# Moving four z tiles by one place and building four power matrices ahead of the loads, in an 8-core SSM and attention layer

## The chip, the cores and the metric
The kernel runs on all 8 cores of one Trainium2 chip. Each core takes one batch entry (of four) and one half of the sequence of 8192 tokens; no core waits for another. The time is the device time of the slowest core, in microseconds (us). A core has five engines that run side by side: TensorE (PE, with the weight load PEld), VectorE (DVE), ScalarE (ACT), GpSimd (POOL) and SyncE (SP), and 16 DMA engines, which the queues of SP and POOL feed here.

## The reference
One layer of a hybrid encoder, cut to what the change touches:

```
hn = rms_norm(h, norm_pre)
u_s, z_s, q, k, v, z_n = split(hn @ w_in)
# S5, both directions, 32 groups x 16 channels, 64 complex states
abar = exp(dt * a);  h_t = abar * h_(t-1) + bbar @ u_t
y_s  = u * D + Re(c @ h_forward) + Re(c @ h_backward)
y_s  = gelu(y_s); y_s *= sigmoid(y_s @ w_glu + b_glu); y_s *= silu(z_s)
y_n  = neighbourhood_attention(q, k, v) * silu(z_n)
h = h + rms_norm(concat(y_s, y_n) @ w_out, norm_post)
h = h + sigmoid(h @ w_gate) * rms_norm(p @ w_ple, ple_norm)
```

A core gives out only its own half of the tokens, but the recurrence needs u of the whole sequence. So u_s is computed for all 16 tiles of 512 tokens, and z_s only for the core's own tiles 8 to 15.

## The kernel before
The program has four phases with a barrier between them; the change touches the first two.

**Phase one, u's stage (phase_a, lines 144 to 599).** It goes through 16 places n = 0 to 15, and the list ORDER says which tile stands at each: 0, 8, 1, 9, 2, 10, ..., 7, 15. At a place TensorE sums the squares (L348, 8 matmuls) and makes u in four groups of 8 matmuls; where the tile is the core's own (t >= 8) it makes z in four more (L358). VectorE scales each group out of PSUM (L535 for u, L545 for z); ScalarE makes the scales (L309, L316) and the squares of the next tile (L290). PSUM's banks 2 to 7 are a ring of six that these groups and the "steps" share.

Between the tiles the recurrence's kernels are made in eight steps p: VectorE makes three products for each (L247 twice and L489), by the table `plan`, which hangs them behind the u groups of places 1 to 11; TensorE turns them into kernels (L371, L378, L388) behind places 2, 4, 5, 7, 8, 9, 10, 11 (`step_after`), and ScalarE and VectorE take them out (L326, L332, L501, L509). `plan` and `step_after` go by place, not by tile. The parameters come from two long chains on VectorE: tables, and factor_tables, once for each direction. scale_weights (L406) multiplies the norm's gain into w_in: u's 512 columns first, z_s's 512 later. GpSimd loads tile n's x when place n-3 has been multiplied (L261), and copies a row of scales for tiles from 7 on (L282).

SP stores u in DRAM when four tiles of a half are there (L562, four stores of 512 KB): behind tiles 3, 7, 11 and 15. The buffer ut holds four tiles of each half, so tile 4 may be written only when the store behind tile 3 has landed, and tile 12 only when the one behind tile 11 has (`d_ut[qt // 2].wait(e, 3)`, ahead of L535).

**Phase two, the states (phase_states, lines 620 to 970).** For each of 32 groups g, TensorE multiplies u by B (L818), VectorE or ScalarE copies the result (L939, L855), and TensorE multiplies it by powers of A (L837), two matrices of seven powers per group. GpSimd builds these (build_powers, L614, one instruction for the matrix b = 2g + d) into four buffers; from b = 4 on it waits until the matrix four before has been used. GpSimd also issues the loads of w_in's k, v, q and z_n columns (L703, L714) and of x (L691). From g = 8 on each g also carries one projection (L801, L805), taken out by VectorE (L930) or ScalarE, with row scales that SP loads (L767). VectorE scales the columns of k and v at g = 6 and 7, and those of q and z_n at g = 16 and 17 (L910).

Of the kernel before, what the change touches and what calls it, by code (L numbers as in the profile page):

```python
# [143 lines left out]
def phase_a(c, BT, CfS, sc, AA, AB, identM, II):  # L144
# [5 lines left out]
    nc, dr, B = c.nc, c.dr, c.banks  # L150
    lo, hi = slice(0, 64), slice(64, 128)
    with ExitStack() as st:
# [42 lines left out]
                          for i in range(4)]  # L195


        ORDER = [t for i in range(8) for t in (i, 8 + i)]
        own = [t >= 8 for t in ORDER]
        n_own = [sum(own[:i]) for i in range(17)]  # L200

# [50 lines left out]
        def pool_prog(q):  # L252
            e = c.pool.on(q)
            q.memset(eps[:], EPS).then_inc(s_const, 1)
            q.memset(ones[:], 1.0).then_inc(s_const, 1)
            q.memset(npi[:], -3.141592653589793).then_inc(s_const, 1)
            for n in range(16):
                if n >= 3:
                    B.wait_full(e, last_of(n - 3))
                for kt in range(8):  # L260
                    d_xt[n % 3].start(q.dma_start(out=xt[n % 3][:, kt, :], in_=xsrc[:, kt, ORDER[n] * 512:(ORDER[n] + 1) * 512]))  # L261
                if n >= 3 and rowed[n - 3]:
                    norm_row(q, e, n - 3)
                if n == 0:
                    for kt in range(8):
                        d_wu.start(q.dma_start(out=wu[:, kt, 0:512], in_=wsrc[:, kt, 0:512]))
                    d_id.start(q.dma_start(out=identM[:], in_=dr["ident"]))
                    d_id.start(q.dma_start(out=II[:], in_=dr["ii"]))
                if n == 0:
                    for kt in range(8):  # L270
                        d_wz.start(q.dma_start(out=wu[:, kt, 512:1024], in_=wsrc[:, kt, 512:1024]))

            for n in (13, 14, 15):
                norm_row(q, e, n)
# [116 lines left out]
        def dve_prog(q):  # L391
# [11 lines left out]
            def scale_weights(d, c0):  # L403
                e.wait_ge(d.sem, 128)
                for kt in range(8):
                    q.tensor_scalar(out=wu[:, kt, c0:c0 + 512], in0=wu[:, kt, c0:c0 + 512], scalar1=npre[:, kt:kt + 1],  # L406
                                    scalar2=None, op0=ALU.mult).then_inc(s_wu, 1)
# [20 lines left out]
            def factor_tables(i, d):  # L428

                ar, ai = par[:, d, 0:32], par[:, d, 32:64]  # L430
                e.wait_ge(s_trig, 2 * i + 6)
                TT(Wre[d][:], Wn[d][:], ycs[d][:], ALU.mult)
                TT(Wi2[d][:], Wn[d][:], ysn[d][:], ALU.mult)
                im, re = Wi2[d], Wre[d]
                s0 = 10 if d == 0 else 9
                gds = slice(d * 32, (d + 1) * 32)
                e.settle(q.tensor_copy(out=sc[lo, 0, :, gds], in_=re[lo, s0:s0 + 7, :]))
                TS(sc[hi, 0, :, gds], im[hi, s0:s0 + 7, :], -1.0, ALU.mult)
                e.settle(q.tensor_copy(out=sc[lo, 1, :, gds], in_=im[lo, s0:s0 + 7, :]))
                e.settle(q.tensor_copy(out=sc[hi, 1, :, gds], in_=re[hi, s0:s0 + 7, :]))  # L440
                ps = lo if d == 0 else hi
                for ri in range(2):
                    e.settle(q.tensor_copy(out=AA[ps, ri, :], in_=re[ps, NK - 1, :]))
                TS(AB[ps, 0, :], im[ps, NK - 1, :], -1.0, ALU.mult)
                e.settle(q.tensor_copy(out=AB[ps, 1, :], in_=im[ps, NK - 1, :]))
                k1 = 1 if d == 0 else 7
                TS(nre[:], re[:, k1, :], -1.0, ALU.add)
                TT(den[:], ar, ar, ALU.mult)
                TT(t1[:], ai, ai, ALU.mult)
                TT(den[:], den[:], t1[:], ALU.add)  # L450
                e.settle(q.reciprocal(out=den[:], in_=den[:]))
                TT(t1[:], nre[:], ar, ALU.mult)
                TT(t2[:], im[:, k1, :], ai, ALU.mult)
                TT(t1[:], t1[:], t2[:], ALU.add)
                TT(cre[:], t1[:], den[:], ALU.mult)
                TT(t1[:], im[:, k1, :], ar, ALU.mult)
                TT(t2[:], nre[:], ai, ALU.mult)
                TT(t1[:], t1[:], t2[:], ALU.subtract)
                TT(cim[:], t1[:], den[:], ALU.mult)
                TS(cin[:], cim[:], neg, ALU.mult)  # L460
                TS(cip[:], cim[:], sgn, ALU.mult)

                def wide(x):
                    return x[:].unsqueeze(2).broadcast_to([128, 32, 16])

                ta = ysn[d][:].rearrange("p k g -> p (k g)")[:, 0:512].rearrange("p (g h) -> p g h", h=16)
                tb = ycs[d][:].rearrange("p k g -> p (k g)")[:, 0:512].rearrange("p (g h) -> p g h", h=16)
                TT(ta, wide(cin), b2[d], ALU.mult)
                TT(tb, wide(cip), b1[d], ALU.mult)
                TT(b1[d], wide(cre), b1[d], ALU.mult)  # L470
                TT(b2[d], wide(cre), b2[d], ALU.mult)
                TT(b1[d], b1[d], ta, ALU.add)
                TT(b2[d], b2[d], tb, ALU.add)
                TS(Wn[d][:], im[:], neg, ALU.mult)
                TS(Wr2[d][:], re[:], sgn, ALU.mult)
                TS(im[:], im[:], -1.0, ALU.mult)
# [42 lines left out]
            factor_tables(0, 1)  # L519
            for n in range(16):  # L520
                if n == 1:
                    scale_weights(d_wz, 512)
                if n == 2:
                    factor_tables(1, 0)
                if n - 1 in step_after:
                    centre(step_after[n - 1])
                qt, part = ORDER[n] // 4, slice((ORDER[n] % 4) * 64, (ORDER[n] % 4 + 1) * 64)
                rs = rsb[n % 2][:]
                e.wait_ge(s_rsb, n + 1)
                for ct in range(4):  # L530
                    k = ("u", n, ct)
                    B.wait_full(e, k)
                    if qt % 2 == 1 and ORDER[n] % 4 == 0:
                        d_ut[qt // 2].wait(e, 3)
                    B.emptied(k, q.tensor_tensor(out=ut[qt // 2][:, ct, :, part], in0=B.f32(k).rearrange("p (j c) -> p j c", j=8),  # L535
                                                 in1=rs.rearrange("p (j c) -> p j c", j=8), op=ALU.mult))
                    if ct < len(plan.get(n, ())):
                        products(*plan[n][ct])
                for ct in range(4 if own[n] else 0):
                    k = ("z", n, ct)  # L540
                    B.wait_full(e, k)
                    z = n_own[n]
                    if z >= 2:
                        d_zt[z % 2].wait(e, z // 2 - 1)
                    B.emptied(k, q.tensor_tensor(out=zt[z % 2][:, ct, :], in0=B.f32(k), in1=rs, op=ALU.mult))  # L545
# [74 lines left out]
def phase_states(c, U, BT, sc, AA, AB, identM, II, ST):  # L620
# [5 lines left out]
    with ExitStack() as st:  # L626
# [69 lines left out]
        def pool_prog(q):  # L696
            e = c.pool.on(q)
            for i in range(3):
                q.memset(sv[i][:], 1.0).then_inc(s_one, 1)
            d_U[0].wait(e, 15)  # L700
            for nm in ("k", "v"):
                for kt in range(8):
                    d_wq[nm].start(q.dma_start(out=wq[:, kt, wcol[nm]:wcol[nm] + 512],  # L703
                                               in_=wsrc[:, kt, 1024 + wcol[nm]:1536 + wcol[nm]]))
            load_tile(e, q, 0)
            for g in range(32):
                if g == 1:
                    d_gt.start(q.dma_start(out=gt[:], in_=dr["gtab"]))
                if g == 2:
                    load_tile(e, q, 1)  # L710
                if g == 8:
                    for nm in ("q", "zn"):
                        for kt in range(8):
                            d_wq[nm].start(q.dma_start(out=wq[:, kt, wcol[nm]:wcol[nm] + 512],  # L714
                                                       in_=wsrc[:, kt, 1024 + wcol[nm]:1536 + wcol[nm]]))
                if g == 16:
                    load_tile(e, q, 2)
                for d in range(2):
                    b = 2 * g + d
                    if b >= 4:  # L720
                        a = b - 4
                        B.wait_full(e, ("Z", a // 2 * 3 + 1 + a % 2))
                    build_powers(q, MM[b % 4], II, sc, d * 32 + g).then_inc(s_mm, 1)
            for T in range(3, 9):
                load_tile(e, q, T)

        def sp_prog(q):
            e = c.sp.on(q)
# [1079 lines left out]
```

## Time and profile before

| what | us |
|---|---|
| median of 3 runs | 1466.95 (1464.33 to 1471.46) |
| profiled execution, its own time | 1467.77 |
| its span, slowest core (core 3) | 1466.1 |
| the other cores' spans | 1451.9 to 1465.4 |
| phase one on core 3 | 0 to 314.6 |
| phase two on core 3, up to the end of its hold-ups | 314.6 to about 446 |

Busy shares over the span: PE 77%, DVE 54%, ACT 47%, POOL 31%. They are averages over phases with different limits, so the reading goes by place and by wait. In the rows, times are in us from the span's start, "xN" is a number of instructions that were merged into a row, and the bracket is the idle time of the engine just before the row, with what ended it.

### The profile page before, as it was taken

Reading aid. Unit: us, or ns where it says so; the run is one execution under the profiler, and the core shown is the slowest. Engines: PE = TensorE matmul, PEld = TensorE weight load, DVE = VectorE, ACT = ScalarE, POOL = GpSimd, SP = SyncE. Lnnn points to the kernel's source line nnn. Section 1 sums busy time; section 2 is a strip of 40 time slices with the busy share of each in tenths; the row PEclk is TensorE's granted clock in tenths of the full one; section 3 lists DMA queues with packets and bytes.
Section 4 is the critical chain, followed back from the end, with each engine's and each line's share of the span. In section 5 each row is a group of like instructions: output and inputs, shape, how many; then the busy total and the mean of one; then the engine's idle time right before and its main releaser. Section 6 shows DMA issues by size and latency. Waiting matters only on the chain. (4 is left out here: it accounts for less than half of the span.)

```text
span 1466.1 us, 22912 instructions; the slowest of 8 cores (1451.9 to 1466.1 us)
## 1 busy us (share of the span) xinstructions
PE 1133.3 (77%) x6768; PEld 536.0 (37%) x6768; DVE 791.1 (54%) x1406; ACT 684.9 (47%) x1157; POOL 450.6 (31%) x570
## 2 busy tenths in 40 slices
PE   0449977942557799889429999999971689999996
PEld 0224433411324444334204444445430234444443
DVE  1887868311653488785102333323330468888875
ACT  1414333401424411885115666666655356666654
POOL 6122312218977511110202323333303012222221
PEclk9979988975889999999759999999995799999998
DMA  9555785679992355455375857786518944544431
GB/s 161 74 72 79 135 154 87 123 145 132 161 176 49 72 120 115 102 121 143 124 114 96 188 106 185 131 171 130 112 36 215 232 128 148 153 161 149 139 116 72
DMA packets 186939, 187.93 MB, mean 128 GB/s; under 512 B 74537, under 2 KB 166569, under 8 KB 184770
## 3 DMA queue, kind: packets, MB, share of 16 engines
q1 hardware_dynamic: 145202, 145.94, 41.3%
q0 software_dynamic: 41616, 40.52, 20.0%
q8 instruction: 58, 0.95, 0.3%
q14 instruction: 63, 0.52, 0.1%
HBM read 165.33 MB, written 60.51 MB: 154 GB/s over the span
## 5 line engine op out<-in xcount | busy, mean ns | idle before, releaser
L1173 ACT ACTIVATE sb_PT<-ps 128x512 bf16<-128x512 f32 (+3 forms) x256 | 138.1, 541 | 133.2 <-PE ps L1242 127.8
L358 PE MATMUL ps<-sb_xt,sb_wu 128*128 128x512 bf16 x768 | 172.3, 384 | 24.2 <-DVE sb_wu L406 20.9
L801 PE MATMUL ps<-sb_xn,sb_wq 128*128 128x512 bf16 (+1 forms) x800 | 179.2, 380 | 8.4 <-DVE sb_sg L930 4.4
L614 POOL TENSOR_TENSOR sb_MMr<-sb_II,sb_sc 128x896 bf16<-128x896 bf16 x64 | 109.2, 1708 | 236.4 <-PE ps L1284 236.4
L261 POOL DMA_DIRECT2D sb_xt<-xT x128 | 68.2, 600 | 187.2 <-PE ps L358 184.3
L1583 PE MATMUL ps<-sb_wgate,sb_h1T 128*128 128x512 bf16 x512 | 119.2, 387 | 7.2 <-DMA sb_wgate<-w_gate 5.9
L1235 PE MATMUL ps<-sb_BT,sb_KT 64*128 64x384 bf16 (+5 forms) x288 | 97.7, 343 | 34.3 <-DMA sb_tab<-g_d 33.8
L1583 PE MATMUL ps<-sb_wout,sb_msT 128*128 128x512 bf16 x512 | 118.7, 386 | 5.0 <-DMA sb_wout<-w_out 3.2
L358 PEld LDWEIGHTS ps<-sb_xt,sb_wu 128*128 128x128 bf16 x768 | 75.8, 99 | 119.7 <-issue 32.9
L614 POOL TENSOR_TENSOR sb_MM<-sb_II,sb_sc 128x896 bf16<-128x896 bf16 x64 | 108.6, 1761 | 24.2 <-PE ps L837 24.2
L801 PEld LDWEIGHTS ps<-sb_xn,sb_wq 128*128 128x128 bf16 x800 | 76.3, 99 | 101.8 <-issue 21.2
L1329 DVE TENSOR_TENSOR sb_wt<-sb_rec,sb_zn 128x512 bf16<-128x512 f32 x32 | 22.6, 707 | 167.4 <-ACT sb_rec L1193 167.4
L930 DVE TENSOR_TENSOR sb_sg<-ps,sb_rsb 128x512 bf16<-128x512 f32 (+1 forms) x100 | 67.9, 681 | 73.6 <-PE ps L801 73.2
L1258 PE MATMUL ps<-sb_PT,sb_V 128*128 128x192 bf16 (+3 forms) x512 | 91.4, 261 | 13.6 <-DMA sb_V<-v_d 13.6
L1422 POOL TENSOR_SCALAR sb_s<-sb_s 128x1 f32<-128x1 f32 x64 | 26.1, 407 | 245.1 <-ACT sb_sqt L1495 242.9
L1322 DVE CAST sb_sx<-ps 128x512 bf16<-128x512 f32 x64 | 44.3, 692 | 98.3 <-PE ps L1284 97.5
L1495 ACT ACTIVATE sb_sqt<-ps 128x1024 bf16<-128x1024 f32 x64 | 65.5, 1023 | 55.8 <-PE ps L1583 53.0
L1242 PE MATMUL ps<-sb_tabI,sb_identM 128*128 128x384 bf16 (+4 forms) x256 | 89.7, 350 | 0.0
L837 PE MATMUL ps<-sb_zb,sb_MM 128*128 128x64 bf16 x672 | 38.6, 202 | 64.7 <-DVE sb_zb L939 41.5
L939 DVE CAST sb_zb<-ps 128x512 bf16<-128x512 f32 x64 | 41.7, 684 | 74.8 <-PE ps L818 74.6
L879 ACT ACTIVATE sb_Zs<-ps 64x64 bf16<-64x64 f32 x192 | 41.5, 216 | 83.6 <-PE ps L837 82.2
L691 POOL DMA_DIRECT2D sb_xn<-xTn x72 | 38.5, 597 | 133.3 <-PE ps L801 133.3
(170 smaller groups left out, 2138.3 us busy)
## 6 DMA issues: line engine op xcount, KB each, us to landing
sb_xt<-xT POOLq DMA_DIRECT2D x128, 128.0 KB, 7.2
sb_xr<-x_own SPq DMA_DIRECT2D x32, 512.0 KB, 5.2
out<-sb_et SPq DMA_DIRECT2D x32, 512.0 KB, 2.7
sb_TZ<-kk_d SPq DMA_DIRECT2D x128, 120.0 KB, 4.4
u_d<-sb_ut SPq DMA_DIRECT2D x16, 512.0 KB, 8.6
sb_U<-u_d SPq DMA_DIRECT2D x64, 128.0 KB, 11.9
sb_xn<-xTn POOLq DMA_DIRECT2D x64, 128.0 KB, 5.9
v_d<-sb_sv SPq DMA_DIRECT2D x34, 192.0 KB, 2.0
```

The costliest lines, as they stand in the source:

```text
L261: d_xt[n % 3].start(q.dma_start(out=xt[n % 3][:, kt, :], in_=xsrc[:, kt, ORDER[n] * 512:(ORDER[n] + 1) * 512]))
L358: ins = q.matmul(B.f32(k), lhsT=wu[:, kt, c0 + ct * 128:c0 + (ct + 1) * 128], rhs=x[:, kt, :], start=(kt == 0), stop=(kt == 7))
L614: return q.tensor_tensor(out=MM[:].rearrange("p k (w c) -> p k w c", w=2), in0=II[:].rearrange("p (w c) -> p w c", w=2).unsqueeze(1).broad ...
L801: ins = q.matmul(B.f32(f)[:, 0:w], lhsT=wq[:, kt, w0 + i * 128:w0 + (i + 1) * 128], rhs=x[:, kt, 0:w], start=(kt == 0), stop=(kt == 7))
L930: B.emptied(f, q.tensor_tensor(out=out, in0=x, in1=r, op=ALU.mult))
L1173: B.emptied(k, q.activation(out=PT[f % 8][0:F.K, 0:F.n], in_=B.f32(k)[0:F.K, 0:F.n], func=AF.Exp))
L1235: q.matmul(out, lhsT=KT[F.p % 2][lo, k0:k0 + F.K], rhs=QT[F.p % 2][lo].rearrange("p (r c) -> p r c", c=64)[:, 8 * blk:8 * (blk + nblk), ST ...
L1242: ins = q.matmul(out[:, rows], lhsT=own, rhs=t, start=False, stop=(t is bias[-1][1]))
L1258: ins = q.matmul(B.f32(k).rearrange("p (r c) -> p r c", c=64)[:, :, STRIP0[a]:STRIP0[a] + w], lhsT=V[F.p % 2][0:F.K, 4 * F.b + a, 64 * F.e ...
L1322: B.emptied(k, q.tensor_copy(out=sx[(2 * g + d) % 4][:], in_=B.f32(k)))
L1495: q.activation(out=sq[:], in_=B.two((nm, R)), func=AF.Square, accum_out=x[:, 2 * k:2 * k + 1]).then_inc(s_sq, 1)
L1583: ins = q.matmul(B.two(k)[:, cs], lhsT=lhsT[:, kt, :], rhs=w[:, kt, cs], start=(kt == 0), stop=(kt == n - 1))
```

## The change
In phase one the other half's tile stands first twice, and the core's own tile 15 moves to the end behind tile 14: ORDER becomes 0, 1, 8, 2, 9, 3, 10, ..., 7, 14, 15. So place 1 has no z, every own tile from 8 to 14 stands one place later than before, and places 14 and 15 both have z. z_s's weights are loaded behind x of place 1 and scaled at place 2, and the second factor_tables goes ahead of the evictions of place 1. In phase two GpSimd builds the matrices b = 0 to 3 before it waits for U and issues its loads.

```
-        ORDER = [t for i in range(8) for t in (i, 8 + i)]
+        ORDER = [0] + [t for i in range(7) for t in (1 + i, 8 + i)] + [15]
...
-                if n == 0:
+                if n == 1:
                     for kt in range(8):
                         d_wz.start(q.dma_start(out=wu[:, kt, 512:1024], in_=wsrc[:, kt, 512:1024]))
...
                 if n == 1:
+                    factor_tables(1, 0)
+                if n == 2:
                     scale_weights(d_wz, 512)
-                if n == 2:
-                    factor_tables(1, 0)
...
             for i in range(3):
                 q.memset(sv[i][:], 1.0).then_inc(s_one, 1)
+            build(e, q, 0)
+            build(e, q, 1)
             d_U[0].wait(e, 15)
...
+                if g >= 2:
+                    build(e, q, g)
...
+        def build(e, q, g):
+
+            for d in range(2):
+                b = 2 * g + d
+                if b >= 4:
+                    a = b - 4
+                    B.wait_full(e, ("Z", a // 2 * 3 + 1 + a % 2))
+                build_powers(q, MM[b % 4], II, sc, d * 32 + g).then_inc(s_mm, 1)
```

VectorE in phase one, before, from the end of the first factor_tables on: the u groups of place 0 (L535), z_s's weights (L406), place 1 with its product and its z (L545), and then the second factor_tables, which begins with L395 on sb_Wre.

```order
L399 TENSOR_SCALAR sb_Wi<-sb_Wi 128x576
L535 TENSOR_TENSOR sb_ut<-ps,sb_rsb 128x8x64 x4
L406 TENSOR_SCALAR sb_wu<-sb_wu,sb_npre 128x512 x8
L535 TENSOR_TENSOR sb_ut<-ps,sb_rsb 128x8x64
L247 TENSOR_TENSOR sb_m<-sb_Wr,sb_par 128x1152
L247 TENSOR_TENSOR sb_m<-sb_Wi,sb_par 128x1152
L489 TENSOR_TENSOR sb_CfS<-sb_m 128x1152
L535 TENSOR_TENSOR sb_ut<-ps,sb_rsb 128x8x64 x3
L545 TENSOR_TENSOR sb_zt<-ps,sb_rsb 128x512 x4
L395 TENSOR_TENSOR sb_Wre<-sb_Wn,sb_ycs 128x576
```

VectorE now, from the end of the second factor_tables on (it stands straight behind the u groups of place 0): place 1 with its product, then z_s's weights, and place 2 with its two products and its z last.

```order
L399 TENSOR_SCALAR sb_Wi<-sb_Wi 128x576
L535 TENSOR_TENSOR sb_ut<-ps,sb_rsb 128x8x64
L247 TENSOR_TENSOR sb_m<-sb_Wr,sb_par 128x1152
L247 TENSOR_TENSOR sb_m<-sb_Wi,sb_par 128x1152
L489 TENSOR_TENSOR sb_CfS<-sb_m 128x1152
L535 TENSOR_TENSOR sb_ut<-ps,sb_rsb 128x8x64 x3
L406 TENSOR_SCALAR sb_wu<-sb_wu,sb_npre 128x512 x8
L535 TENSOR_TENSOR sb_ut<-ps,sb_rsb 128x8x64
L247 TENSOR_TENSOR sb_m<-sb_Wre,sb_par 128x8x128
L247 TENSOR_TENSOR sb_m<-sb_Wn,sb_par 128x8x128
L489 TENSOR_TENSOR sb_Bf<-sb_m 128x1024
```

The four evictions of z (L545) stood ahead of the second factor_tables and of step 0's last product; they now stand behind that product.

TensorE at the end of phase one, before: behind the last step (L388) come places 12 to 15, where x64 is a tile with z and x32 one without.

```order
L388 MATMUL ps<-sb_CfS,sb_BL 128x128 x8
L348 MATMUL ps<-sb_sq,sb_onesA 128x512 x8
L358 MATMUL ps<-sb_xt,sb_wu 128x512 x32
L348 MATMUL ps<-sb_sq,sb_onesA 128x512 x8
L358 MATMUL ps<-sb_xt,sb_wu 128x512 x64
L348 MATMUL ps<-sb_sq,sb_onesA 128x512 x8
L358 MATMUL ps<-sb_xt,sb_wu 128x512 x32
L348 MATMUL ps<-sb_sq,sb_onesA 128x512 x8
L358 MATMUL ps<-sb_xt,sb_wu 128x512 x64
```

TensorE in the same place now:

```order
L388 MATMUL ps<-sb_CfS,sb_BL 128x128 x8
L348 MATMUL ps<-sb_sq,sb_onesA 128x512 x8
L358 MATMUL ps<-sb_xt,sb_wu 128x512 x64
L348 MATMUL ps<-sb_sq,sb_onesA 128x512 x8
L358 MATMUL ps<-sb_xt,sb_wu 128x512 x32
L348 MATMUL ps<-sb_sq,sb_onesA 128x512 x8
L358 MATMUL ps<-sb_xt,sb_wu 128x512 x64
L348 MATMUL ps<-sb_sq,sb_onesA 128x512 x8
L358 MATMUL ps<-sb_xt,sb_wu 128x512 x64
```

Three of the four last places have z now, where two had; one tile's z (32 matmuls) has moved behind the last step.

GpSimd at the start of phase two, the difference (L703 and L705, L708 and L710, are the same lines before and now, moved by the edit):

```order
 L699 MEMSET sb_sv 128x768 x3
-L703 DMA sb_wq<-w_in 128x512 x16
+L614 TENSOR_TENSOR sb_MM<-sb_II,sb_sc 128x896 x4
+L705 DMA sb_wq<-w_in 128x512 x16
 L691 DMA sb_xn<-xTn 128x256 x8
-L614 TENSOR_TENSOR sb_MM<-sb_II,sb_sc 128x896 x2
-L708 DMA sb_gt<-gtab 128x4352
-L614 TENSOR_TENSOR sb_MM<-sb_II,sb_sc 128x896 x2
+L710 DMA sb_gt<-gtab 128x4352
 L691 DMA sb_xn<-xTn 128x512 x8
 L614 TENSOR_TENSOR sb_MM<-sb_II,sb_sc 128x896 x12
```

Four builds have moved ahead of 25 loads.

SP's stores of u and of the kernels in phase one, before: the two stores of u (L562) behind tiles 3 and 11 stand together, with one row store (L579) between them.

```order
L590 DMA kk_d<-sb_kst 16x8x128 x8
L562 DMA u_d<-sb_ut 1024x1x256 x4
L579 DMA rs_d<-sb_rsn 1x512
L562 DMA u_d<-sb_ut 1024x1x256 x4
L570 DMA zs_d<-sb_zt 128x2048
```

SP now:

```order
L590 DMA kk_d<-sb_kst 16x8x128 x8
L562 DMA u_d<-sb_ut 1024x1x256 x4
L579 DMA rs_d<-sb_rsn 1x512
L590 DMA kk_d<-sb_kst 16x8x128 x8
L570 DMA zs_d<-sb_zt 128x2048
L579 DMA rs_d<-sb_rsn 1x512
L590 DMA kk_d<-sb_kst 16x8x128 x8
L562 DMA u_d<-sb_ut 1024x1x256 x4
```

The store behind tile 3 stands at place 5 instead of 6, the one behind tile 11 at place 8 instead of 7.

## Rows read from the trace of the kernel before

**Rows 1.** Spans and mean granted clock of the slowest and the fastest core.
```profile
core 3: 1466.1 us, clock 0.911
core 5: 1451.9 us, clock 0.911
```
**Rows 2.** Timeline of core 3, VectorE at places 3, 6 and 8: start, length, engine, line, tiles, [idle before].
```profile
115.86 0.69 DVE L535 TENSOR_TENSOR sb_ut<-ps,sb_rsb 128x512 bf16<-128x512 f32 x1 [5.66 <-ACT sb_rsb L316]
126.39 2.47 DVE L545 TENSOR_TENSOR sb_zt<-ps,sb_rsb 128x512 bf16<-128x512 f32 x4
...
159.66 0.69 DVE L535 TENSOR_TENSOR sb_ut<-ps,sb_rsb 128x512 bf16<-128x512 f32 x1 [3.44 <-PE ps L358]
...
191.08 0.69 DVE L535 TENSOR_TENSOR sb_ut<-ps,sb_rsb 128x512 bf16<-128x512 f32 x1 [6.99 <-DMA u_d<-sb_ut]
```
**Rows 3.** Timeline of core 5, VectorE, at places 3 and 8.
```profile
113.56 0.69 DVE L535 TENSOR_TENSOR sb_ut<-ps,sb_rsb 128x512 bf16<-128x512 f32 x1 [4.50 <-ACT sb_rsb L316]
...
184.16 0.69 DVE L535 TENSOR_TENSOR sb_ut<-ps,sb_rsb 128x512 bf16<-128x512 f32 x1 [2.37 <-PE ps L358]
```
**Rows 4.** Timeline of core 3, TensorE: place 12's squares, and the last tile with z.
```profile
259.65 1.89 PE L348 MATMUL ps<-sb_sq,sb_onesA 128*128 128x512 bf16 x8
...
294.18 13.98 PE L358 MATMUL ps<-sb_xt,sb_wu 128*128 128x512 bf16 x64
```
**Rows 5.** Timeline of core 5, TensorE: steps behind places 8 and 9, place 12's squares.
```profile
193.16 1.01 PE L371 MATMUL ps<-sb_identM,sb_Bf 128*128 128x128 bf16 x8 [4.00 <-DVE sb_BL L489]
...
195.22 3.62 PE L348 MATMUL ps<-sb_sq,sb_onesA 128*128 128x512 bf16 x8
...
215.46 0.35 PE L378 MATMUL ps<-sb_CfS,sb_Bc 128*16 128x16 bf16 x8 [2.26 <-DVE sb_ut L535]
...
217.03 3.06 PE L348 MATMUL ps<-sb_sq,sb_onesA 128*128 128x512 bf16 x8
...
251.53 1.89 PE L348 MATMUL ps<-sb_sq,sb_onesA 128*128 128x512 bf16 x8
```
**Rows 6.** Timeline of core 3, SP: the stores of u behind tiles 3 and 11.
```profile
163.22 17.88 SPq L562 DMA_DIRECT2D u_d<-sb_ut  x4
```
**Rows 7.** Timeline of core 1, VectorE, tile 4's first eviction.
```profile
194.81 0.69 DVE L535 TENSOR_TENSOR sb_ut<-ps,sb_rsb 128x512 bf16<-128x512 f32 x1 [11.22 <-DMA u_d<-sb_ut]
```
**Rows 8.** Timeline of core 3, GpSimd's queue in phase two.
```profile
336.81 8.45 POOL L703 DMA_DIRECT2D sb_wq<-w_in  x16 [20.16 <-DMA sb_U<-u_d]
...
349.28 3.59 POOL L614 TENSOR_TENSOR sb_MM<-sb_II,sb_sc 128x896 bf16<-128x896 bf16 x2
...
360.77 20.13 POOL L614 TENSOR_TENSOR sb_MM<-sb_II,sb_sc 128x896 bf16<-128x896 bf16 x12
...
389.31 26.72 POOL L614 TENSOR_TENSOR sb_MM<-sb_II,sb_sc 128x896 bf16<-128x896 bf16 x16
...
420.22 6.84 POOL L614 TENSOR_TENSOR sb_MM<-sb_II,sb_sc 128x896 bf16<-128x896 bf16 x4
```
**Rows 9.** Timeline of core 3, TensorE's waits in phase two.
```profile
351.46 0.53 PE L837 MATMUL ps<-sb_zb,sb_MM 128*128 128x64 bf16 x7 [13.95 <-POOL sb_MM L614]
...
362.90 0.53 PE L837 MATMUL ps<-sb_zb,sb_MM 128*128 128x64 bf16 x7 [4.06 <-POOL sb_MM L614]
```
**Rows 10.** Timeline of core 3, VectorE in phase two.
```profile
372.85 10.05 DVE L910 TENSOR_SCALAR sb_wq<-sb_wq,sb_npre 128x512 bf16<-128x512 bf16 x8
...
384.02 2.31 DVE L910 TENSOR_SCALAR sb_wq<-sb_wq,sb_npre 128x512 bf16<-128x512 bf16 x8
...
393.34 0.42 DVE L930 TENSOR_TENSOR sb_sg<-ps,sb_rsb 128x256 bf16<-128x256 f32 x1 [2.14 <-PE ps L801]
...
420.67 8.12 DVE L910 TENSOR_SCALAR sb_wq<-sb_wq,sb_npre 128x512 bf16<-128x512 bf16 x8
```
**Rows 11.** Line 767 of core 3, 330 to 400 us: SP's loads of row scales, issue to landing.
```profile
337.81 39.28 SPq L767 DMA_DIRECT2D sb_rsb<-rs_d  x2
DMA to landing us min/median/max: 16.7/35.2/53.7
```

More of the change, by code:

```diff
@@ L717, in pool_prog @@
                     load_tile(e, q, 2)
[L718 to L723, printed above, removed]
+                if g >= 2:
+                    build(e, q, g)
             for T in range(3, 9):
                 load_tile(e, q, T)
+        def build(e, q, g):
[5 more added lines that the diff above has]
+                build_powers(q, MM[b % 4], II, sc, d * 32 + g).then_inc(s_mm, 1)
         def sp_prog(q):
```

## The prediction, on record before the run
> **What bounds the kernel now.** I read first the spans of the cores: they differ by 14 us, 1466.1 against 1451.9, at the same clock [rows 1]. So the slowest core has something that core 5 has not, and the wait table and the timeline of both show it in phase one. At place 8 VectorE of core 3 stands 6.99 us for the store of u behind tile 3 [rows 2]; core 1 stands 11.22 us there [rows 7]; core 5 stands 2.37 us, and for TensorE [rows 3]. From place 3's first eviction to place 12's squares core 5 takes 251.53 - 113.56 = 138.0 us [rows 3, 5], core 3 takes 259.65 - 115.86 = 143.8 [rows 2, 4]. The store costs core 3 those 5.8 us (less than the idle time that names it, since part of it would have been a wait for TensorE anyway).
>
> In that stretch VectorE is the bound, with its products, and TensorE waits for it and pays for each pause twice: behind a pause of 4.00 us the squares take 3.62 us, behind one of 2.26 us 3.06, against 1.89 behind place 11 [rows 5]: nearly twice, as of TensorE's two clock levels, 1.2 and 2.4 GHz, the lower one against the higher. Behind place 11 there are no products left and TensorE is the bound to the end of the phase: 64 matmuls in 13.98 us, and 48.5 us from place 12's squares to the last matmul [rows 4].
>
> In phase two the timelines of GpSimd and TensorE show a chain: U lands at 336.8, GpSimd then issues loads before it builds, and TensorE waits 13.95 us for the first matrix and 4.06 for the fifth [rows 8, 9]. From there GpSimd builds without a pause, at 20.13 / 12 = 1.68 us each, so the groups run at its pace.
>
> **The sum for phase one (core 3).**
> - Place 2's z: its four evictions (2.47 us [rows 2]) stood ahead of step 0's last product and stand behind it now, where VectorE waited 5.66 us anyway. z_s's weights and factor_tables only change places among themselves, on an engine that is full either way. Place 3 begins about 2 us earlier: -2 (bounds -2.5 and 0).
> - The store of u: tile 3 is evicted at place 5 and tile 4 at place 7, the same two places apart as before (159.66 to 191.08 - 6.99 = 184.1, so 24 us [rows 2]). But the second 2 MB behind tile 11, which SP issued straight behind the first (it was busy with the first four for 17.88 us [rows 6]), now comes three places later. I take the wait as gone: -5.8 (bounds -5.8 and 0).
> - Places 3 to 11 hold four tiles with z instead of five. VectorE has four evictions less: -2.5.
> - That z is made behind the last step, where TensorE is the bound: 32 matmuls, half of 13.98 us: +7.0. This term is firm, as nothing else can stand beside it; that both last places have z is where it shows.
> - TensorE's pauses: the steps behind places 5, 9 and 11 now follow a tile without z, so TensorE has only 8 us of u to do beside two or three products of some 4 us each; with places 8 and 10, where three products stand beside 15 us, there are up to five slow restarts in the stretch where before there were three (places 8, 9, 10). Each costs 3.62 - 1.89 = 1.7 us: +3.5 for two more; bounds 0 and +6 (three more and their waits).
>
> Sum: -2 - 5.8 - 2.5 + 7.0 + 3.5 = +0.2 us on core 3. On core 5, where no store is waited for, the same sum is +6.0. So the phase evens the cores out rather than getting shorter.
>
> Hidden at nothing: the loads. x of place 1 is issued ahead of z_s's weights, and these are needed some 25 us later than before; cover is the whole of factor_tables.
>
> **The sum for phase two (core 3, times as before, relative to U).** Four builds (two rows of about 3.6 us, the first of them shown [rows 8]) run while U is still under way. The fifth build starts when the loads are issued, at about 354.2 instead of 360.8: 6.6 us earlier, and the waits of 13.95 and most of 4.06 us go; TensorE then stands for the fifth matrix instead. What is late next?
> - VectorE's scaling of k's columns took 10.05 us, as against 2.31 for v's [rows 10]. The twelve builds end at 360.77 + 20.13 = 380.9 and the scaling at 382.9, two us later, which is what seven of its eight instructions take; so its first one was held until the builds ended. These end 6.6 us earlier, and this shifts along.
> - The first eviction of a projection, at 393.34 [rows 10], also needs the row scales, and these land at 337.81 + 53.7 = 391.5 [rows 11]. By its chain it would be ready at 386.7. Nothing in the change makes the landing earlier. So at this point only 1.8 us are won, and behind the waiting instruction VectorE's copies of the next group queue, then TensorE.
> - GpSimd meanwhile builds on, up to four matrices ahead. Behind it the groups no longer run at its pace (26.72 / 16 x 2 = 3.34 us per group [rows 8]), and its four builds from 420.22, which held up the scaling of q's columns (8.12 us [rows 8, 10]), end earlier by more than 1.8. The gain that stays lies between 1.8 and 6.6; I take 4, as the landing binds but not the rest of the chain. Later loads and stores follow the groups. So: -4 (bounds -6.6 and 0, the latter if a load other than this one is late too).
>
> On this hold: it cost 10.05 - 2.31 = 7.7 us, over four to five builds [rows 8, 10]. The Trainium skill (SBUF — State Buffer, "SBUF: two separate sides") says that VectorE and GpSimd share one pair of ports under an exclusive lock, and whichever instruction starts first holds it for its whole length. By that, VectorE would get in after one build and each of its eight would wait for one, 8 x 1.68 = 13.4 us; the row has 10.05, so the measurement decides. By the rule the scaling would end 3.4 us later, and the gain here would be near nothing, which is the first rival below.
>
> **The result.** Core 3: 1466.1 + 0.2 - 4 = 1462.3 us of span; core 5: 1451.9 + 6.0 - 6.6 = 1451.3 at best, so it stays behind core 3. The profiled execution's own time was 1467.77, 1.7 above its span, and the median of the runs 1466.95; the change of -3.8 us brings the median to 1463.1.
>
> **Rivals.**
> - *Phase two gives nothing*: the early builds are hidden by the landing of the row scales and by VectorE held at the port. For it speaks that 391.5 is only 1.8 before the eviction; against it that GpSimd's pace governs the groups before and after. 1466.95 + 0.2 = 1467.1.
> - *Faster*: TensorE's restarts stay at three and phase two gives all 6.6. Phase one -3.3, in all -9.9: 1457.0. For it: behind the pause of 2.26 us the squares were not slow in full, 3.06 us [rows 5], and the new pauses may be shorter still. Against it: the 3.62 us behind 4.00, and the landing.
> - *Slower*: the store behind tile 3 is late all the same. Core 1's row has 11.22 us for it; VectorE then stands at place 7 as it stood at place 8, nothing is taken off for the store, and the moved z is paid in full. The price is 11.22 less the 2.4 us that VectorE would wait for TensorE, 8.8 us; -3.8 + 8.8 = +5.0: 1472.0. It decides from a landing later than about 22 us behind tile 3's last eviction. For it: 24 us apart was not enough on two cores. Against it: those had the second store beside the first.
> - *The change does not do what it says*: the order of instructions shows that it does.
>
> **How the numbers follow.** What a measurement of this kernel can tell from no change is about 0.5%, 7.3 us: faster means below 1459.6, slower above 1474.3. Forecast 0.40, phase two gives nothing 0.15, faster 0.30, slower 0.15. The first two lie within the bound. The slower rival at its price, 1472.0, is just within it too; with the bound of the restarts on top (+2.5) and little from phase two (+2) it is at 1476.5, and I give 0.12 of its 0.15 to that side. So: faster 0.30, same 0.58, slower 0.12. The likeliest case alone spans 1460 to 1467 (its restarts one up or down, phase two 1.8 to 6.6). The range for 8 in 10 reaches to the faster case with all its bounds and over the slower one's price: 1454 to 1473.
>
> **What would show it.** Right: no wait for u's store at places 7 and 10; from place 12's squares to the last matmul 7 us more than the 48.5 of before; slow squares behind places 5, 9 and 11; cores within a few us of each other at the end of phase one; phase two's first matrix not waited for, the fifth waited for until about 20 us behind U's landing, and the first projection's eviction ended by the load of the row scales. Wrong: fast squares behind those places, a wait for u's store, or a first projection that does not wait for the load; and a median below 1459.6 or above 1474.3.

## The result, and the profile after

The changed kernel takes 1475.87 us (median of 7 runs), the kernel before 1466.95 (7 runs beside them): ratio 1.0055, 95% interval 1.0036 to 1.0074. It is slower by 0.55%, where 1463.1 was forecast, and lies 2.9 us above the range. In some runs of any of these kernels the cores of one half of the chip, or of both, show a lower granted clock and the time is longer by over 1%; ratios and mean lengths of a phase leave such runs out, medians do not.

Spans of the changed kernel by core, with the mean granted clock. Those of before, slowest and fastest, are in [rows 1].

```profile
core 0: 1471.7 us, clock 0.911
core 1: 1468.4 us, clock 0.914
core 2: 1474.3 us, clock 0.914
core 3: 1471.5 us, clock 0.907
core 4: 1470.9 us, clock 0.913
core 5: 1465.9 us, clock 0.903
core 6: 1466.9 us, clock 0.912
core 7: 1473.7 us, clock 0.904
```

The cores are closer together (8.4 us instead of 14.2), and core 5, which was the fastest, has lost 14.0 us. The clock is about what it was (0.903 to 0.914 now, 0.904 to 0.914 before), so the time has gone into waiting or into work. Lines from phase_states' GpSimd program on stand 7 further down than in the front part (L837 is L844 now, L910 is L917, L930 is L937); some just behind `build` moved by less (L703 is L705).

The part of the timeline of core 3 that shows it, where phase one ends (columns: start, length, engine, line, operation, tiles, idle time before and what ended it; POOL is GpSimd, SPq is SyncE's queue):

```profile
308.20 1.08 POOL L282 COPY sb_rsn<-sb_rsb 1x512 f32<-1x512 f32 x1 [17.86 <-DMA rs_d<-sb_rsn]
308.83 0.38 PE L358 MATMUL ps<-sb_xt,sb_wu 128*128 128x512 bf16 x1
309.31 0.69 DVE L545 TENSOR_TENSOR sb_zt<-ps,sb_rsb 128x512 bf16<-128x512 f32 x1 [1.04 <-PE ps L358]
310.09 0.35 SPq L570 DMA_DIRECT2D zs_d<-sb_zt  x1
310.54 3.76 SPq L579 DMA_DIRECT2D rs_d<-sb_rsn  x3
312.94 1.07 POOL L282 COPY sb_rsn<-sb_rsb 1x512 f32<-1x512 f32 x1 [3.66 <-DMA rs_d<-sb_rsn]
323.49 0.36 SPq L736 DMA_DIRECT2D sb_npre<-npre  x1
323.49 2.08 POOL L699 MEMSET sb_sv<- 128x768 bf16 x3 [9.48 <-POOLq L594]
```

The same place of the kernel before, core 3:

```profile
309.04 0.34 SPq L570 DMA_DIRECT2D zs_d<-sb_zt  x1
...
311.84 1.07 POOL L282 COPY sb_rsn<-sb_rsb 1x512 f32<-1x512 f32 x1 [13.26 <-DMA rs_d<-sb_rsn]
...
314.56 2.08 POOL L699 MEMSET sb_sv<- 128x768 bf16 x3 [1.65 <-POOLq L594]
```

The last store of z is issued at 310.09 and the last row copy starts at 312.94. The copy is over at 314.0 and the row stores are issued by 314.3, and no engine has work again before phase two starts at 323.49: 13.4 us behind the store. Before the change phase two began 5.5 us behind it (309.04, 314.56). GpSimd's own row already says what its first instruction of phase two stood for: 9.48 us for GpSimd's queue at the barrier (POOLq L594), 1.65 before. Line L594 is the barrier. Each engine's queue has an instruction DRAIN there, which ends here just behind the engine's last work on TensorE (drain over at 309.3, last matmul at 309.2) and on VectorE (310.1, last eviction at 310.0). That line of the kernel before, core 3 (durations in ns, min/median/max, then the start in us):

```profile
L594 POOLq DRAIN  x1: 2481/2481/2481, 311.8 to 311.8; - x1
```

and of the changed kernel, core 3:

```profile
L594 PEldq DRAIN  x1: 4075/4075/4075, 305.2 to 305.2; - x1
L594 DVEq DRAIN  x1: 703/703/703, 309.4 to 309.4; - x1
L594 POOLq DRAIN  x1: 10316/10316/10316, 312.9 to 312.9; - x1
L594 SPq DRAIN  x1: 7/7/7, 315.4 to 315.4; - x1
```

SyncE, TensorE and VectorE are through by 315.4. GpSimd's drain lasts until 323.2, 9.2 us behind the end of its last copy. It took 2.48 us on all eight cores before and 10.31 to 10.32 us on all eight after, to the hundredth the same whatever the core: 7.8 us, which every core pays, of the 8.9 by which the median rose. So the question for the experiments was which part of the change makes this drain long. The wait table of SyncE's queue names TensorE's queue as what its barrier waited for (8.1 us), but that queue's drain was over at 309.3. For SyncE only the line of the barrier shows the drain.

### The profile page after: what moved, and what is told of

It is laid out like the page before. It is cut to its first block and busy times, and to the rows that moved or that the text cites. A ratio compares the mean times of both kernels' runs of the same rounds, so it can differ in the third digit from the quotient of the medians.

```text
span 1474.3 us, 22784 instructions; the slowest of 8 cores (1465.9 to 1474.3 us)
## 1 busy us (share of the span) xinstructions
PE 1126.8 (76%) x6640; PEld 537.2 (36%) x6768; DVE 787.9 (53%) x1406; ACT 684.8 (46%) x1157; POOL 450.1 (31%) x570
## 5 line engine op out<-in xcount | busy, mean ns | idle before, releaser
L937 DVE TENSOR_TENSOR sb_sg<-ps,sb_rsb 128x512 bf16<-128x512 f32 (+1 forms) x100 | 67.9, 681 | 79.5 <-PE ps L808 71.1
L844 PE MATMUL ps<-sb_zb,sb_MM 128*128 128x64 bf16 x672 | 38.7, 202 | 62.8 <-DVE sb_zb L946 48.5
L1249 PE MATMUL ps<-sb_tabI,sb_identM 128*128 128x384 bf16 (+4 forms) x244 | 85.1, 349 | 0.0
L946 DVE CAST sb_zb<-ps 128x512 bf16<-128x512 f32 x64 | 41.7, 684 | 75.7 <-PE ps L825 71.6
```

Source lines behind the costliest of these rows:

```text
L937: B.emptied(f, q.tensor_tensor(out=out, in0=x, in1=r, op=ALU.mult))
L1249: ins = q.matmul(out[:, rows], lhsT=own, rhs=t, start=False, stop=(t is bias[-1][1]))
```

## Experiments

Each ratio is against runs of the kernel before on the same chip. Two of the chips ran it less evenly than the first (1462 to 1480 us on one), so the length of the drain, which does not scatter, decides wherever it can.

**The two parts alone.** First the order of places with z_s's weights and the tables (all hunks of the diff but the last two):

> The order of places, z_s's weights behind the second tile and the exchanged tables alone; the matrices are built as before. In the changed kernel GpSimd's DRAIN at the end of phase one (L594) takes 10.3 us on every core, 2.5 before, and the barrier waits for it. Theory A: this is due to what stands just ahead of the drain in time on GpSimd, its last two row copies 4.7 us apart instead of 14.3, which the new order brings. Then this kernel has the 10.3 us drain and is slower than before by 8 + 1, about 1476, or a little more since phase two gains nothing. Rival B: it is due to what follows the drain, the builds put ahead of the loads. Then the drain takes 2.5 us here and the kernel comes out at 1467 to 1468.

Measured: ratio 1.0079 (1.0050 to 1.0108), median 1476.19. Drain of core 3:

```profile
L594 POOLq DRAIN  x1: 10321/10321/10321, 309.8 to 309.8; - x1
```

Then the builds alone (the last two hunks):

> The four early builds alone, with the order of places as before. Theory A (what stands ahead of the drain on GpSimd makes it long): drain 2.5 us, phase one as before, and phase two's 3.5 us show: 1463 to 1464. Rival B (the builds that follow make the drain long): drain 10.3 us, 1467 + 7.8 - 3.5 = 1471.

Measured: ratio 0.9962 (0.9936 to 0.9989), median 1461.46, 4.1 us below its own runs of before. Core 3:

```profile
L594 POOLq DRAIN  x1: 2481/2481/2481, 310.8 to 310.8; - x1
```

So the long drain comes with the order and not with what is queued behind it. The builds are a gain of about 4 us, the forecast for phase two: 4.2 by the medians, 5.6 by the ratio (its interval allows 1.6 to 9.4), and 3.7 in the mean length of phase two. Rival B fell.

**What stands just ahead of the drain.** Place 12's copy ahead of the last tile's loads:

```
+                if n == 15:
+                    norm_row(q, e, 12)
                 if n >= 3:
                     B.wait_full(e, last_of(n - 3))
```

> The changed kernel, but place 12's row copy stands ahead of the last tile's eight loads on GpSimd and not behind them, so that three copies in a row stand ahead of the drain, as before the change, instead of four. Theory A1 (the number of copies in a row behind the last load decides): drain 2.5 us, about 1468. Theory A2 (the time between the last two copies decides): still 4.7 us apart, drain 10.3 us, 1476, no change.

Measured: ratio 1.0065 (1.0039 to 1.0091), drain 10.32 us on all cores. Then the row store ahead of the last store of u:

```
+                if n == 15:
+                    store_row(q, e, 12)
                 if t % 4 == 3:
```

> The changed kernel, but SyncE issues the store of place 12's row ahead of the last store of u and not behind it, so that place 14's copy is released some 10 us earlier and the last two copies stand 14 us apart again. Theory A2 (the time between the last two copies decides): drain 2.5 us, about 1468. Theory A1 (the number of copies in a row decides): drain 10.3 us, 1476, no change.

Measured: ratio 1.0050 (1.0028 to 1.0072), and on core 3 the last copies stand 18.5 us apart (15.5 on core 0), yet the drain is what it was:

```profile
305.51 1.09 POOL L282 COPY sb_rsn<-sb_rsb 1x512 f32<-1x512 f32 x1 [13.26 <-DMA rs_d<-sb_rsn]
323.99 1.07 POOL L282 COPY sb_rsn<-sb_rsb 1x512 f32<-1x512 f32 x1 [17.39 <-DMA rs_d<-sb_rsn]
```

```profile
L596 POOLq DRAIN  x1: 10321/10321/10321, 324.0 to 324.0; - x1
```

Theory A fell in both forms: neither the number of copies in a row nor the time between the last two sets the drain.

**The loads at the start.** What is left of the order on GpSimd is where z_s's eight loads of weights stand. On the kernel before, this one line:

```
-                if n == 0:
+                if n == 1:
                     for kt in range(8):
                         d_wz.start(...)
```

> The kernel before with one thing of the new order: GpSimd issues z_s's weights behind the second tile instead of ahead of it. The order alone gave GpSimd the drain of 10.3 us; neither the number of copies behind the last load nor the time between them made it. Theory C (which loads stand where in GpSimd's stream makes it): drain 10.3 us at the end of phase one. Rival D (that the row copies fall on even places, a tile's loads later, makes it): drain 2.5 us.

and on the same chip the reverse, the new order with the loads where they were:

> The new order of places alone, with z_s's weights still ahead of the second tile and the tables in their old order. Theory C (the place of the weights' loads in GpSimd's stream makes the long drain): drain 2.5 us. Rival D (the row copies on even places make it): drain 10.3 us, and about 1476.

Measured: the loads alone 1476.38 (one run; before 1468.04 there). GpSimd's timeline of core 3:

```profile
10.66 0.69 POOL L268 DMA_DIRECT2D sb_II<-ii  x1
11.19 4.38 POOL L261 DMA_DIRECT2D sb_xt<-xT  x8
15.33 4.45 POOL L271 DMA_DIRECT2D sb_wu<-w_in  x8
19.48 4.52 POOL L261 DMA_DIRECT2D sb_xt<-xT  x8
```

and the drain's line:

```profile
L594 POOLq DRAIN  x1: 10321/10321/10321, 304.0 to 304.0; - x1
```

The new order with early loads, core 3 (three runs; the one not left out took 1470.14):

```profile
L594 POOLq DRAIN  x1: 2481/2481/2481, 313.3 to 313.3; - x1
```

Both agree: sixteen instructions that change places at 11 to 19 us decide what GpSimd's drain takes at 312 us. Theory C held and D fell.

**The whole change with the loads early.**

> The change in full, new order and early builds, but z_s's weights are issued ahead of the second tile, as before the change. The loads' place alone gave the order of before a drain of 10.3 us, and the new order with the loads early had 2.5. Theory (the place of these eight loads in GpSimd's stream is the whole of the 7.8 us, and the rest of my prediction holds): drain 2.5 us, gap from the last z store to phase two 5.6 us, and about 1476 - 8 = 1468, or 1467 as the median of before less what phase two gives on the slowest core. Rival (the early builds and the order together cost something more, on the cores whose rest after phase one was no shorter): 1471 or more.

Measured: drain 2.48 us and 5.55 to 5.61 us from the last z eviction to phase two on all cores; ratio 1.0007 (0.9968 to 1.0045), which puts it at the 1467 to 1468 of the theory. The interval is wide; the rival's 1471 is 1.0027 and is not excluded by the ratio alone.

**Hiding the drain.** The last two row copies go to ScalarE, and SyncE stores the last rows ahead of its last stores of u and z:

```
-            for n in (13, 14, 15):
-                norm_row(q, e, n)
+            norm_row(q, e, 13)
...
+            norm_row(q, e, 14)      # at the end of ScalarE's program
+            norm_row(q, e, 15)
...
+                if n == 15:         # SyncE, ahead of tile 15's store of u
+                    for m in range(12, 16):
+                        if rowed[m]:
+                            store_row(q, e, m)
```

On the changed kernel:

> The changed kernel with the last two row copies on ScalarE instead of GpSimd, and SyncE's stores of the last rows ahead of its last stores of u and z, so that GpSimd's last instruction of phase one lies 20 us ahead of the end and its drain, long or short, is hidden. Theory (the drain is all that made the change slower; 7.9 us): phase one ends 2 to 3 us behind the last z store, so the gap of 13.4 us from that store to phase two becomes 3 to 5.5 and the time about 1476 - 8 to 10 = 1466 to 1468. Rival (something else holds the barrier, or it is not the drain that costs): gap stays over 10 us, 1474 or more.

Measured: ratio 0.9976 (0.9965 to 0.9986), median 1465.17. Its barrier, core 3:

```profile
L601 POOLq DRAIN  x1: 10341/10341/10341, 285.5 to 285.5; - x1
...
L601 SPq DRAIN  x1: 7/7/7, 310.6 to 310.6; - x1
```

The drain is as long as ever, but starts 25 us ahead of the end and nobody waits for it; phase two (310.88) follows the last z store (307.64) after 3.2 us instead of 13.4. The ratio falls by 0.79%, 11.6 us, for 10.2 us off the gap. With the drain out of the way the loss is gone; 2.3 of the 10.2 us are more than the 7.9 that the change had added, as the row stores and the last copy no longer stand behind the z store either. The same on the builds alone:

> The early builds with the order of before, and the same move of the last row copies to ScalarE. The builds alone measured 1461.5. Theory (phase one's end is the chain last z store, row store landing, row copy, drain; 5.5 us in all): the gap shrinks to 3 us and the kernel gains 2 to 3 us over the builds alone, 1459, the fastest of all. Rival (the gap is set by the z store's own landing and the barrier, whatever the copies do): gap still 5 us, 1461.

Measured: ratio 0.9956 (0.9942 to 0.9969), median 1462.29: faster than both kernels. Against the builds alone (0.9962) the intervals overlap, so the 2 us off the gap (from 5.6 to between 3.3 and 3.5 us behind the last z eviction, on every core) are seen in the traces and not in the times.

**What in the loads makes it.** Three sequences on the kernel before, and one more instruction ahead of the drain on the changed one. The weights behind the third tile (`if n == 2`):

> The kernel before, with z_s's weights issued behind the third tile. What makes the drain long is open; this tells whether it is that they are issued behind the second tile exactly. Theory C1 (any place other than the one of before makes it): drain 10.3 us. Rival C2 (it hangs on the exact sequence, and is not a matter of late or early): another length, 2.5 us or one between.

```profile
L594 POOLq DRAIN  x1: 9667/9667/9667, 309.6 to 309.6; - x1
```

The second and third tile exchanged (`for n in [0, 2, 1] + list(range(3, 16))`):

> The kernel before, with the weights in place, but the third tile's eight loads issued ahead of the second's: the same number of loads exchanged, none of them weights. Theory C3 (any exchange of loads in GpSimd's stream there makes the drain long): 10.3 us. Rival C4 (it is the weights' loads): 2.5 us.

```profile
L594 POOLq DRAIN  x1: 2481/2481/2481, 300.5 to 300.5; - x1
```

z_s's weights ahead of u_s's:

> The kernel before, with z_s's weights issued ahead of u_s's, still between the first and the second tile: the same sixteen loads of weights exchanged for each other. So far the drain was 2.48 us with z_s's weights behind the first tile (also with the second and third tiles exchanged), 10.32 behind the second, 9.67 behind the third. Theory H (it hangs on how many loads of tiles stand ahead of the last load of weights): 2.48 us. Rival I (any other sequence of the weights makes it long): over 9 us.

```profile
L592 POOLq DRAIN  x1: 2481/2481/2481, 309.5 to 309.5; - x1
```

And a small memset behind the last copy of the changed kernel (`q.memset(idle[:], 1.0)`):

> The changed kernel with one more instruction on GpSimd, a small memset behind the last row copy, so that the drain follows a memset on 128 partitions and stands one place later in GpSimd's stream. Theory F (the 10.3 us are outstanding work of GpSimd's loads, which the drain settles whatever is ahead of it): 10.2 to 10.4 us. Rival G (they are tied to the one-partition copy directly ahead of the drain, or to the drain's place in the stream): another length, 2 us or less.

```profile
L596 POOLq DRAIN  x1: 10337/10337/10337, 308.5 to 308.5; - x1
```

So the drain is 2.48 us in every kernel with one tile's loads ahead of the weights, also with tiles or weights exchanged among themselves (C3 and I fell, H held), 10.32 with two tiles ahead of the last weights and 9.67 with three (C1 fell: 9.67 is neither value). The lengths are the same to 2 ns over the cores of each of these kernels. Their times, one to two runs each (1472 to 1488 us in the profiled ones, where the chips' runs of before have 1462 to 1480), decide nothing. The memset ran inside the drain and left it as it was (10.34), so neither the copy just ahead of the drain nor one instruction more ahead of it sets its length (G fell). Theory F had this length right, but that the drain settles outstanding work of the loads is not shown. All these loads are of the kind that the page of the profile calls software_dynamic, 21,024 packets on core 3 up to 330 us, in the kernel before, the changed one and three other orders alike. What GpSimd does in those 8 us stays open: from 315 to 320 us the trace of the changed kernel, core 3, has no DMA packet and no engine busy.

**The bound of the row scales.** The last forecast that could be tested was that phase two's first projection waits for the load of the row scales. On the last version above, these loads are issued ahead of the second half of U and of the slow load by column:

```
             load_u(e, q, 0)
+            load_row(e, q, 0)
+            load_row(e, q, 1)
             load_u(e, q, 1)
```

> The early builds, the last two row copies on ScalarE, and SyncE's two loads of the row scales ahead of the second half of the loads of U and of the slow load of the scales by column. With the builds early the first projection's eviction waits 6.6 to 7.1 us for the row scales. Theory (that load binds there, and nothing else that is late stands behind it): the eviction no longer waits for it, and phase two gains up to 6 us more, 1456 to 1458. Rival (the evictions are then held by TensorE's projections and GpSimd's pace, as the waits behind the first one are): within 2 us of 1462, and U's second half lands later.

VectorE of core 3 at the first projection, first with the loads in their old order (the version above, where phase two starts at 312.5), then with them early (it starts at 304.1):

```profile
389.20 0.42 DVE L944 TENSOR_TENSOR sb_sg<-ps,sb_rsb 128x256 bf16<-128x256 f32 x1 [7.13 <-DMA sb_rsb<-rs_d]
```

```profile
355.32 10.05 DVE L924 TENSOR_SCALAR sb_wq<-sb_wq,sb_npre 128x512 bf16<-128x512 bf16 x8
...
375.74 0.42 DVE L944 TENSOR_TENSOR sb_sg<-ps,sb_rsb 128x256 bf16<-128x256 f32 x1 [2.05 <-PE ps L815]
```

The load is no longer what it waits for; the eviction comes 71.6 us into the phase instead of 76.7 with the loads in their old order. Over the cores the phase takes 395.9 us on average against 398.8: of the 5.1 us, 2.9 stay. Ratio to before 0.9938 (0.9898 to 0.9978), some 1458 where before is 1466.95: the lowest ratio of all, though its interval reaches over the version ahead of it and over the rival's 1462. By the rows the load did bind, as the theory had it, with half the gain that it allowed.

## Why the prediction was wrong

**The step that failed** is "Hidden at nothing: the loads." It asked when x of place 1 and z_s's weights are needed, found factor_tables as cover, and stopped there. That was right for the data: in the changed kernel's first 100 us no engine of any core waits for a load but ScalarE, for x of place 0. But the eight loads moved past eight others in GpSimd's queue, and the price came at the end of that queue's phase, 7.8 us of drain at a barrier that all engines wait for. The sum for phase one also ended at the last store of z and took the stretch from there to phase two as fixed; its length, 5.5 us of a drain, a store and a copy, had been in the trace of before and stood in no term. The size of the drain could not be read from before, since there it was 2.48 us; that GpSimd's queue was last at the barrier could (its 1.65 us stand in the row at 314.56), and the moved loads were GpSimd's. The signs that the prediction had named for its two phases came, the waits, the slow squares and the cores close together (they start phase two within 2.8 us, before within 9.7), and none of them looked at this stretch.

**Phase one's other terms, core 3.** No core waits for u's store any more: that term (-5.8) had the wait right, though its size shows only in the sum below, and the slower rival fell. TensorE's squares behind places 5 to 11 of the changed kernel, core 3:

```profile
148.81 3.62 PE L348 MATMUL ps<-sb_sq,sb_onesA 128*128 128x512 bf16 x8
166.49 1.89 PE L348 MATMUL ps<-sb_sq,sb_onesA 128*128 128x512 bf16 x8
176.78 1.89 PE L348 MATMUL ps<-sb_sq,sb_onesA 128*128 128x512 bf16 x8
198.21 3.23 PE L348 MATMUL ps<-sb_sq,sb_onesA 128*128 128x512 bf16 x8
214.34 3.62 PE L348 MATMUL ps<-sb_sq,sb_onesA 128*128 128x512 bf16 x8
236.14 3.04 PE L348 MATMUL ps<-sb_sq,sb_onesA 128*128 128x512 bf16 x8
252.07 3.61 PE L348 MATMUL ps<-sb_sq,sb_onesA 128*128 128x512 bf16 x8
...
295.23 13.98 PE L358 MATMUL ps<-sb_xt,sb_wu 128*128 128x512 bf16 x64
```

Five of the seven are slow, behind places 5, 8, 9, 10 and 11, the five that the prediction named. Up to place 12's squares core 3 is 7.6 us earlier (252.07 against 259.65 in [rows 4]; the terms up to there made -8.5, with one of the two new slow restarts in place 12's own squares), and from them to the last matmul it takes 309.2 - 252.1 = 57.1 us against 48.5: 8.6 more, where the terms made 7.0 for the moved z and 1.7 for the squares of place 12 themselves, slow now. Together +1.05 at the last z store, against +0.2. On core 5 this store moved by 308.3 - 300.9 = +7.4, against +6.0, so the cores did end close together.

**Phase two.** The gain was sized right and for the reasons given. The changed kernel's rows, core 3, GpSimd, TensorE and VectorE:

```profile
345.54 8.52 POOL L705 DMA_DIRECT2D sb_wq<-w_in  x16 [13.28 <-DMA sb_U<-u_d]
...
362.75 20.26 POOL L614 TENSOR_TENSOR sb_MM<-sb_II,sb_sc 128x896 bf16<-128x896 bf16 x12
...
365.00 0.53 PE L844 MATMUL ps<-sb_zb,sb_MM 128*128 128x64 bf16 x7 [10.49 <-POOL sb_MM L614]
...
374.95 10.05 DVE L917 TENSOR_SCALAR sb_wq<-sb_wq,sb_npre 128x512 bf16<-128x512 bf16 x8
...
400.80 0.42 DVE L937 TENSOR_TENSOR sb_sg<-ps,sb_rsb 128x256 bf16<-128x256 f32 x1 [7.60 <-DMA sb_rsb<-rs_d]
```

The first matrix is not waited for, the fifth is (10.49 us, 365.00 - 345.54 = 19.5 us behind U's landing), and the first projection's eviction waits for the row scales: 77.3 us into the phase, where the prediction had 391.5 - 314.56 = 76.9. The phase is 3.4 us shorter on core 3 (403.1 to 399.7), 3.7 on average with the builds alone (401.8 to 398.1), against 4. The average of the changed kernel is only 1.8 shorter (400.0). With the order alone it was 1.1 longer (402.9), but over the seven kernels whose code for phase two is that of before it was 401.3 to 402.9, one trace each, so this part is not sized; why it varies is open.

VectorE's scaling of k's columns again lasted 10.05 us on core 3 and ended two us behind the twelve builds (385.0 and 383.0), as in [rows 8, 10]. It moved along with the builds, as the prediction had it. The prediction had weighed a rule of the Trainium skill ("SBUF — State Buffer", section "SBUF: two separate sides"): whichever of VectorE and GpSimd starts first holds the shared ports for its whole instruction. By it the prediction's estimate was 13.4 us; the changed kernel has 10.05 again on core 3 (9.30 on core 5, 9.46 on core 1), so for the length of this hold the measurement stands.

**The sum once more.** Core 3: +1.05 of work, +7.9 from the z store to phase two, -3.5 for the rest, +5.4 in all: 1466.1 to 1471.5. Without the drain it would have been -2.5, against -3.8 in the forecast. The kernel with the whole change and the short drain bears this out only roughly: its ratio of 1.0007 is some 1468, and its interval (0.9968 to 1.0045) holds both no gain and the forecast's 0.9974. Core 2, the slowest now, stood level with core 3 at the start of phase two and lost the other 3 us behind it; the last phase was 1.8 us longer on average than before (361.2 against 359.4), and it varied from 357.0 to 361.2 over the kernels here, whose code for it is the same. What sets that is open.

The chances gave "slower" 0.12, all of it to one mechanism (the store of u). The fact that an engine's queue had loads moved in it had no rival of its own.

## What to carry to other kernels

Read the stretch at each barrier as a term of its own: from the last store to the first instruction of the next phase, and which engine's drain ends last. When loads change places in GpSimd's stream, look at that engine's next drain as well as at who needs the data. Where it can be had, give GpSimd nothing late in a phase: here, with its last instruction some 24 us ahead of the barrier, a drain of 10 us cost nothing, and moving two small copies to ScalarE and the row stores forward took more off the changed kernel (0.79%) than the early builds had given (0.38%).

## What was not expected of the hardware

GpSimd's drain took 2.48, 9.67 or 10.32 us depending on which of its loads, issued some 300 us earlier and long landed, stood ahead of which, the same to some ns on all eight cores. It was 10.34 with a memset inside it. Where it started while the last loads were still being issued, in the two kernels with the order of before and the copies on ScalarE, it took 5.7 to 8.4 us, another length on each core; with 12 to 14 us between these loads and the drain, in the changed kernel with the copies on ScalarE, 10.33 to 10.35. None of these lengths shows in the busy times, and SyncE's wait table puts the wait down to another engine's queue; GpSimd's own row behind the barrier names GpSimd's.
